# Sparse attention of a hybrid decoder layer: all copies of transposed probabilities on VectorE instead of shared between VectorE and ScalarE

**Profiler page.** The page is one execution under the profiler, slowest core; times in us unless marked ns, Lnnn a source line. Parts: engine busy times, 40 slices in busy tenths (PEclk is TensorE's granted clock), DMA queues, the critical chain, the costliest instruction groups (busy, mean ns, idle before and its releaser), DMA issues. The chain is left out here.

```text
span 3304.1 us, 36310 instructions
## 1 busy us (share of the span) xinstructions
PE 2945.8 (89%) x12954; PEld 1701.1 (51%) x12955; DVE 1365.1 (41%) x2969; ACT 968.6 (29%) x1892; POOL 501.2 (15%) x515
## 2 busy tenths in 40 slices
PE   8999999999988689999989979999799899769990
PEld 5544444444437455565545546666444355456660
DVE  3412121211212866666565558888311111152227
ACT  1111000000003545555554446666311022113332
POOL 0221101101101411212130120000311000011116
PEclk9999999999997789999999979999899999879995
DMA  3211112111218101011010031010643433625848
GB/s 122 79 62 70 67 57 70 67 69 59 70 60 268 39 4 57 11 36 65 25 73 18 14 101 39 1 39 1 240 136 133 160 127 127 257 83 203 330 165 312
DMA packets 125604, 323.46 MB, mean 98 GB/s; under 512 B 13200, under 2 KB 53776, under 8 KB 117392
## 3 DMA queue, kind: packets, MB, share of 16 engines
q1 hardware_dynamic: 105168, 247.56, 21.2%
q0 software_dynamic: 14096, 51.39, 4.7%
q10 hardware_dynamic: 6192, 22.55, 1.7%
HBM read 206.43 MB, written 115.02 MB: 97 GB/s over the span
## 5 line engine op out<-in xcount | busy, mean ns | idle before, releaser
L313 PE MATMUL p_ps<-token_sums,p_ws 128*128 128x512 f32 x768 | 340.0, 592 | 0.0
L313 PEld LDWEIGHTS p_ps<-token_sums,p_ws 128*128 128x128 f32 x768 | 145.9, 190 | 183.7 <-issue 183.7
L313 PE MATMUL p_ps<-xnT,p_w 128*128 128x512 f32 x512 | 232.7, 597 | 5.2 <-PEq L59 5.2
L1697 PE MATMUL o_ps<-o_w,o_mT 128*128 128x512 f32 x512 | 224.4, 597 | 14.3 <-DMA o_w<-in_w_out 14.3
L1051 PE MATMUL b_po<-b_probT,vsw 128*64 128x256 f32 (+1 forms) x1824 | 234.2, 375 | 0.0
L341 DVE TENSOR_TENSOR p_kept<-p_ps,p_kept 128x512 f32<-128x512 f32 x96 | 66.4, 692 | 391.2 <-PE p_ps L313 391.2
L1123 DVE CUSTOM_DVE_ANT_0 b_prob_s<-b_pq,b_sel 128x640 f32<-128x640 f32 (+5 forms) x192 | 168.2, 910 | 115.3 <-PE b_pq L1015 111.7
L323 ACT ACTIVATE p_kept<-p_ps 128x512 f32<-128x512 f32 x32 | 19.1, 597 | 651.2 <-PE p_ps L313 651.2
L1289 PE MATMUL d_pq<-d_keys,d_q 64*128 64x512 f32 (+3 forms) x640 | 185.9, 579 | 26.5 <-DVE d_seg_max L1394 14.8
L1394 DVE CUSTOM_DVE_ANT_0 d_prob<-d_pq,d_bias 128x1024 f32<-128x1024 f32 (+6 forms) x192 | 168.0, 909 | 66.3 <-PE d_pq L1289 63.6
L1075 ACT ACTIVATE b_prob_s<-b_prob_s,b_neg 128x1152 f32<-128x1152 f32 (+15 forms) x128 | 152.7, 1194 | 132.2 <-DVE b_neg L1131 132.0
(11 more groups left out here) (278 smaller groups left out, 4528.5 us busy)
## 6 DMA issues: line engine op xcount, KB each, us to landing
projT<-p_stage SPq DMA_DIRECT2D x128, 256.0 KB, 2.3
y<-e_y ACTq DMA_DIRECT2D x43, 512.0 KB, 4.3
p_w<-in_wt SPq DMA_DIRECT2D x16, 1024.0 KB, 5.4
gates_T<-projT SPq DMA_DIRECT2D x16, 1024.0 KB, 9.3
wgu<-in_w_gu SPq DMA_DIRECT2D x4, 4096.0 KB, 15.7
y<-m_zeros POOLq DMA_DIRECT2D x20, 512.0 KB, 11.8
p_xin<-in_x SPq DMA_DIRECT2D x16, 512.0 KB, 3.8
mergedT<-m_stage SPq DMA_DIRECT2D x8, 1024.0 KB, 10.8
```

The costliest lines, as they stand in the source:

```text
L313: mm = nc.tensor.matmul(ps[n % 8][:], weights[:, k, :], moving[:, k, :], start=(k == 0), stop=(k == HK - 1))
L1697: mm = nc.tensor.matmul(ps[b][k][:], mT[:, b, dt, :], w[:, dt, k * 512:(k + 1) * 512], start=(dt == 0), stop=(dt == DT - 1))
```

**Timings so far.**

| | us |
|---|---|
| median of 3 runs (3309.24 to 3319.95) | 3309.82 |
| the profiled execution's own time | 3306.21 |
| its span | 3304.1 |
| PE busy, whole span | 2945.8 (89%) |
| DVE busy, whole span | 1365.1 (41%) |
| ACT busy, whole span | 968.6 (29%) |

**Task.**

```python
s = jnp.einsum('bqghd,bgqld->bghql', qc, kg).astype(jnp.float32) * scale
dist = (t[:, None] - tok).astype(jnp.float32)[:, :, None]
p_sel = masked_softmax(s - sl * dist, (tok <= t[:, None])[:, :, None])
o_sel = jnp.einsum('bghql,bgqld->bqghd', p_sel.astype(dt), vg)
...
s = jnp.einsum('bqghd,bkgd->bghqk', qc, kwc).astype(jnp.float32) * scale
d_i = t[:, None] - kpos[None, :]
valid = (d_i >= 0) & (d_i < WINDOW) & (kpos[None, :] >= 0)
p_win = masked_softmax(s - sl * d_i.astype(jnp.float32), valid)
o_win = jnp.einsum('bghqk,bkgd->bqghd', p_win.astype(dt), vwc)
return gc[..., 0:1] * o_cmp + gc[..., 1:2] * o_sel + gc[..., 2:3] * o_win
```

**Change tried.** The plan is removed. Every copy of transposed probabilities is VectorE's; ScalarE keeps the exponentials and, once in each unit, the copy of the transposed gate and softmax scales (kind "R"). The order of operations on each engine is otherwise made by the same loops.

```diff
-def copiers(flats, segs, cycles, seg_cycle):
-    by_dve = [False] * len(flats)
-    scaling, exping = {}, {}
-    for n, (_, _, _, _, nb, _) in enumerate(segs):
-        c = seg_cycle[n]
-        scaling[c] = scaling.get(c, 0) + GROUPS * (nb * P * 1.2 + 150)
-        exping[c + 1] = exping.get(c + 1, 0) + GROUPS * (nb * P + 400)
-    for c in range(cycles):
-        dve, act = scaling.get(c, 0), exping.get(c, 0)
-        for f in (2 * c, 2 * c + 1):
-            if f >= len(flats):
-                continue
-            cols = GROUPS * len(flats[f][3]) * P
-            if flats[f][1] in "SW" and dve + 1.3 * cols < act + 1.2 * cols:
-                by_dve[f] = True
-                dve += 1.3 * cols
-            else:
-                act += 1.2 * cols
-    return by_dve
...
-    by_dve = copiers(flats, segs, cycles, seg_cycle)
+
+    by_dve = [x[1] in "SW" for x in flats]
```

**Forecast.** TensorE was taken to bound sparse attention, busy 685.90 of 730.00 us. Losses of 10 and 14 us against a gain of 22 us gave +2 us, so 3312 us, with a range of 3297 to 3331 us.

**After the run.** The kernel now needs 0.52% more time.

The changed kernel took 3328.69 us against 3310.73 us before (medians of 6 runs each). The ratio is 1.0052, with a 95% interval of 1.0041 to 1.0063: a small but clear loss, of 18 us by the medians. One of the changed kernel's six runs took 5127.64 us at a granted clock of 0.55 instead of 0.94; the ratio is that of the others, and without it the median is 3328.68 us.

The account below looks back on a forecast made before the run.

Parts of the forecast that it names:

- no change: Whole kernel: a time within 0.3% of before, forecast at 3312 us, chance 0.50.
- The sum: Sparse attention: two losses of 10 and 14 us against 22 us won at ScalarE's copies, +2 us.
- the strongest way to the other side: VectorE's chain slips 0.2 us in 140 cycles with scores: 28 + 14 - 22 = +20 us, 3330 us; slower had 0.32.
- a second term of the sum: Some 20 cycles scoring two segments: one copy ahead of the second scaling costs 0.7 us each, about 14 us.
- the moved work itself is off the path: Sparse attention: VectorE rises to about 570 us of 730, ScalarE falls to about 263, both below TensorE.
- The gain: ScalarE: copies no longer behind exponentials, removing most of 21.4 us waits and some of 30.4 us weight-load waits, say 22 us.
- The loss from the second copy: VectorE's second copy, behind group 0's scaling, is ready just when TensorE wants its bank: up to 0.1 us in some 100 cycles.
- the forecast's own case: Cycles with a 640-wide scaling of 822 ns, plus 83 ns to read the accumulator, ahead of VectorE's second copy.
- The loss in some 20 cycles that score two segments: VectorE: one copy ahead of the second scaling costs 0.7 us in each such cycle, about 14 us.
- its 28 us for the slips: VectorE's chain slipping behind by 0.2 us in 140 cycles with scores, 28 us of loss.

**Why the prediction's range held and its "no change" did not.**

**Main cause.** The change lost 18 us (3310.73 to 3328.69, a ratio of 1.0052, 1.0041 to 1.0063) because VectorE's list places the second copy of a cycle between the two scalings, so that it stands behind the scaling of group 0, and TensorE's next transposes wait for its PSUM bank. With both copies placed ahead of the scalings, and nothing else changed, the kernel took 3285.73 us: 43 us less than the changed kernel, and 23 less than the kernel before, at 3308.72 us beside it (0.9926, 0.9910 to 0.9943). TensorE's waits for VectorE's copies rose from 6.7 to 25.0 us with the change, and were 7.1 us with both copies ahead. The loss was partly hidden by a gain within the same change: copies that had stood behind exponentials on ScalarE. Moving only the 43 copies of cycles without scores took 3288.04 us (0.9937), moving only the 166 of cycles with scores 3355.87 us (1.0140).

- *The forecast was 3312 us, no change, 3297 to 3331 us.* The measured 3328.69 us lies within the range, near its end, but the loss of 0.52% is beyond the 0.3% of "no change". The sum gave +2 us, the measured difference is +18. The range held by its upper end, which came from the strongest way to the other side and not from the sum; and a second term of the sum, 10 us too large, hid part of the miss of the first.
- *TensorE bounds the stage, and the moved work itself is off the path.* Right. VectorE's busy time rose from 435 to 554 us there (570 was forecast: two copies in a row take 1.29 us together, and not two times 0.69), ScalarE's fell from 374 to 270. With the same 554 us and the copies in another order, the stage ended 40 us earlier than in the changed kernel: the last transposes of the scales started at 1887.0 us instead of 1926.9.
- *The gain: some 22 us as the copies no longer stand behind exponentials.* Right. The cycles without scores in or ahead of them became 22.7 us shorter, and 23.4 us when only their copies were moved; TensorE's waits for ScalarE's copies went from 21.4 us to nothing.
- *The loss from the second copy, ready just when its bank is wanted: up to 0.1 us in 100 cycles, 10 us in all.* This is the step that failed. It measured 35.4 us, over the 138 cycles that follow a cycle with scores (24.5 in the 79 that have scores themselves, 10.9 in the 59 that have not). The order was named rightly, but the copy is late, and not just in time: 75 of these cycles were delayed, by 0.48 us each, and the others not at all. Behind a 640-wide scaling, the forecast's own case, the delay was 15.1 us in 33 of 63 cycles. The sum had the length of the scaling but not its start. In a cycle that scores 8 blocks, TensorE starts at 1288.27 us (in the kernel with both copies first), and the scaling of group 0, 1.22 us long, starts at 1291.42, 3.15 us in, as it waits for the scores. A copy behind it can't start before some 4.4 us and ends at some 5.1 us, where the next cycle's transposes want its bank 4.7 us in. In the changed kernel such a place shows four transposes at 1292.24, a copy that starts at 1292.45, and weight loads of the other four that waited 0.53 us for it; the cycle takes 4.883 us instead of 4.286.
- *The loss in some 20 cycles that score two segments, 0.7 us each: 14 us.* Too large: the 16 such cycles became 4.2 us longer in all, nearly all of it in seven of them, at 0.3 to 0.8 us. They lie within the 59 cycles with scores but none ahead, or were not delayed; those 59 became 3.4 us longer. So the sum of 10 + 14 - 22 reads 35.4 + 3.4 - 22.7 = +16.1 us as measured cycle by cycle.
- *The strongest way to the other side: VectorE's chain slips by 0.2 us in 140 cycles, 3330 us.* This is near to what happened. The second transposes of the 138 cycles behind a cycle with scores started 36.6 us later in sum, 0.27 us each on average. The total came close partly by luck, as its 28 us for the slips were too few and its 14 us for cycles with two segments too many. It should have been the main case, with the start of the scaling read from the timeline.

The Trainium skill, "Perfetto Trace Analysis", section "Optimization Strategy", says to find the gaps on the engine that is to be optimized, which semaphore it waits for there and which instruction updates it. By that method the trace of the changed kernel leads to the copy on VectorE within two steps: TensorE's weight loads wait 76.3 us for it, and it starts behind a scaling. The same page, section "Identifying the Most-Contended Engine", says that matmul busy time does not tell how close to its limit TensorE is. This case's traces agree: PE's busy time rose by 18 us in the stage (683.90 to 701.99) with the same matmuls, and was 683.08 us in the kernel with both copies ahead of the scalings, which was 43 us faster.

**What to carry to other kernels.**

Room on an engine says too little of what work moved to it will cost; ask what stands ahead of it in the engine's list. Here a short copy that frees a bank belonged ahead of a long scaling that still waited for its own input: the same 456 copies on the same engine cost +18 or -23 us, by order alone. When a change moves the time little, split it by the kind of place it touches: here +39 and -23 us lay beneath the +16, and the whole gain could be had with a fifth of the change, the 43 copies of cycles without scores (3288.04 us, for 3285.73 with all moved and placed ahead).

**What the runs showed of the hardware.**

A wide copy of 128x512 fp32 from PSUM takes 686 ns on VectorE and 589 ns on ScalarE, a narrow one of 256 columns 420 and 380 ns. The Trainium skill, "VectorE: DVE Perf Modes", section "The TRN2 errata", has for a copy from PSUM to SBUF 120 cycles plus the columns at 0.96 GHz on VectorE and 172 plus the columns at 1.2 GHz on ScalarE; estimates from that page are 658 and 570 ns for the wide copy. The traces come out 4% and 3% above them. The 97 ns more for each copy moved to VectorE did not show in the time: with all 209 moved and placed ahead of the scalings the kernel took 3285.73 us, with only 43 moved 3288.04 us, a difference within the spread of the runs.
